# Two re-layouts around a depthwise convolution as SBUF-to-SBUF copies, and one LayerNorm subtraction on GpSimd

**Profiler page.** How to read it: one execution, slowest core, us unless ns; L and a number is a source line. 1 busy time by engine, 2 the same in 40 slices (tenths; PEclk the granted TensorE clock), 3 DMA queues, 4 the chain that set the end, 5 groups by cost and what they waited for, 6 DMA issues and landing times.

```text
span 929.6 us, 14762 instructions; the slowest of 8 cores (908.7 to 929.6 us)
## 1 busy us (share of the span) xinstructions
PE 847.6 (91%) x5040; PEld 833.2 (90%) x5040; DVE 414.8 (45%) x701; ACT 250.6 (27%) x509; POOL 211.9 (23%) x275
## 2 busy tenths in 40 slices
PE   3978988999999999898999999999679879999994
PEld 1768888999999999797999999999669879999994
DVE  1428586222221588857611222256576762232224
ACT  3212353110132332235311013233113541101122
POOL 1102124101141350303310114136012141111132
PEclk9978998999999999899899999999789999999998
DMA  9385765555755579588565575458965857577664
GB/s 242 98 277 176 207 229 181 181 176 170 223 190 185 156 220 293 181 229 269 181 213 167 157 246 192 153 160 246 260 165 134 286 172 236 185 208 268 214 196 133
DMA packets 78120, 187.22 MB, mean 201 GB/s; under 512 B 15952, under 2 KB 57552, under 8 KB 64336
## 3 DMA queue, kind: packets, MB, share of 16 engines
q0 software_dynamic: 25008, 149.17, 50.5%
q1 hardware_dynamic: 51408, 35.79, 13.7%
q10 hardware_dynamic: 1632, 1.31, 0.4%
HBM read 168.29 MB, written 18.68 MB: 201 GB/s over the span
## 4 chain that ended last, share of the span: by engine, by line
PE 78%; DMA 9%; DVE 6%; issue 3%; ACT 1%; SPq 1%; POOL 1%; DVEq 0%; ACTq 0%; POOLq 0%
PE ps L326 72%; PE ps L344 4%; DMA U_d<-ust 2%; DMA us_out<-us 2%; DMA wsl<-w 2%; DMA X<-xpT 1%; DVE hT L598 1%; DMA yfT<-VS_d 1%; DVE X L746 1%; DVE cw L618 1%; PE ps L316 1%; DVE X L605 1%; DMA usm<-us_out 1%; DVE yfT L618 1%; PE ps L357 1%
## 5 line engine op out<-in xcount | busy, mean ns | idle before, releaser
L326 PE MATMUL ps<-hT,wsl 128*128 128x384 f32 (+1 forms) x3072 | 522.1, 329 | 22.6 <-DVE us L640 9.0
L326 PEld LDWEIGHTS ps<-hT,wsl 128*128 128x128 f32 x3072 | 512.1, 190 | 29.3 <-issue 29.3
L326 PE MATMUL ps<-yfT,wsl 128*128 128x384 f32 (+1 forms) x1440 | 244.8, 331 | 1.3 <-DMA wsl<-w 0.8
L326 PEld LDWEIGHTS ps<-yfT,wsl 128*128 128x128 f32 x1440 | 243.1, 193 | 1.9 <-issue 1.9
L754 DVE TENSOR_TENSOR yfT<-ps,tmp 128x384 fp32r<-128x384 f32 (+1 forms) x132 | 70.6, 535 | 261.1 <-PE ps L326 261.0
L571 ACT ACTIVATE tmp<-ps 128x384 f32<-128x384 f32 (+1 forms) x132 | 62.3, 474 | 347.6 <-PE ps L326 345.7
L867 POOL DMA_DIRECT2D wsl<-w x107 | 58.4, 546 | 424.4 <-PE ps L326 411.8
L443 ACT ACTIVATE sq<-X 128x384 fp32r<-128x384 f32 (+1 forms) x144 | 70.4, 502 | 112.5 <-DVE X L760 59.2
L760 DVE TENSOR_TENSOR X<-X,ps 128x384 f32<-128x384 f32 x96 | 50.2, 529 | 93.2 <-PE ps L326 93.2
L598 DVE SCALAR_TENSOR_TENSOR hT<-X,par,bcr 128x384 fp32r<-128x384 f32 (+1 forms) x96 | 79.4, 867 | 24.3 <-ACT bcr L466 24.3
L900 POOL TENSOR_TENSOR acc<-acc,sq 128x384 f32<-128x384 f32 (+1 forms) x64 | 61.6, 971 | 26.8 <-ACT sq L443 25.7
(11 more groups left out here) (52 smaller groups left out, 336.4 us busy)
## 6 DMA issues: line engine op xcount, KB each, us to landing
wsl<-w POOLq DMA_DIRECT2D x107, 1024.0 KB, 6.3
wsl<-wd POOLq DMA_DIRECT2D x48, 704.0 KB, 5.1
X<-xpT SPq DMA_DIRECT2D x8, 768.0 KB, 17.1
ypT<-X SPq DMA_DIRECT2D x8, 768.0 KB, 9.7
U_d<-ust SPq DMA_DIRECT2D x8, 384.0 KB, 8.0
V_d<-cvo SPq DMA_DIRECT2D x8, 384.0 KB, 3.1
yfT<-V_d SPq DMA_DIRECT2D x8, 384.0 KB, 5.3
U<-U_d SPq DMA_DIRECT2D x4, 400.0 KB, 10.0
```

What stands on the lines that cost most here:

```text
L326: mm = e.matmul(ps[:, k, 0:n1 - n0], wsl[:, n % NSLOT, (kc * mw + m) * 128:(kc * mw + m + 1) * 128], src[:, kc, n0:n1], start=(kc == 0), s ...
```

**Timings so far.**

- time, median of 3 runs: 929.59 us
- the profiled execution's own time: 931.14 us
- span of the profiled core (core 1, the slowest): 929.6 us
- spans of the other seven cores: 908.7 to 918.2 us
- mean granted TensorE clock, core 1: 0.962
- PE (TensorE) busy: 847.6 us (91%)
- DVE (VectorE) busy: 414.8 us (45%)
- ACT (ScalarE) busy: 250.6 us (27%)
- POOL (GpSimd) busy: 211.9 us (23%)
- chain that ended last: PE, DMA, DVE: 78%, 9%, 6%

**Computes.**

```python
D_MODEL, SEQ, DEC_BATCH, DEC_SEQ = 1024, 2048, 128, 8
GROUP_W, K_A, K_B, D_FF = 512, 3, 31, 2816
def layer(x, hist_a, hist_b, ...):
    z = rmsnorm(x, g_mix) @ w_in                      # 1024 -> 5 * 512
    b_gate, c_gate, v, glu_val, glu_gate = jnp.split(z, 5, axis=-1)
    conv_a, new_a = causal_dwconv(c_gate * v, hist_a, conv_a_w)      # width 3
    y_a = b_gate * conv_a
    u_b = glu_val * jax.nn.sigmoid(glu_gate)
    conv_b, new_b = causal_dwconv(u_b, hist_b, conv_b_w)             # width 31
    y_b = jax.nn.silu(layernorm(conv_b + conv_b_bias, ln_b_g, ln_b_b))
    x = x + jnp.concatenate([y_a, y_b], axis=-1) @ w_out
    h2 = rmsnorm(x, g_ffn)
    f = jax.nn.silu(h2 @ w_gate) * (h2 @ w_up)
    x = x + f @ w_down
    return x, new_a, new_b
# outputs: rmsnorm(x, g_final) of prompt and sample, and the new histories
```

**Patch.** The two trips through HBM are replaced by copies inside SBUF. Each slab of u is moved in 16 copies, one for each phase p and each 32 channels q, from 32 partitions of `ust` to 32 partitions of `U4`; the convolution's output is moved to `cbT` in the same way. In the last group the decode columns have 16 copies of their own for each slab and each direction, so that this group issues 256 such copies, and each of the first two 128. The partition order of the convolution becomes (phase, channel), and the mask and taps follow. The last 8 columns of u are kept for the next group in `uth`. GpSimd builds two of the four convolution weight tiles of a slab where it built one, and does the subtraction of the mean in the LayerNorm, between its weight loads; VectorE did it before. The statistics of the second RMSNorm's first block, and the products behind them, come later in the order of the work. x and y lie in HBM in blocks, so that one partition's share of a load is contiguous there.

```diff
         U4 = sb("U4", [128, NU4, 4, HIST + 128 + NSEQ_S * SCOL], F32R)
-        ust = sb("ust", [128, NUS, TGMAX], F32R)
-        us32 = sb("us32", [128, 2, 128])
+        ust = sb("ust", [128, NUS, P, HIST + NMAX], F32R)
+        uth = sb("uth", [128, 4, P, HIST], F32R)
+        us32 = sb("us32", [128, 4, 128])
...
-                        if dc == 0 and bi:
+                        if dc == 2 and bi:
                             stat(g, "n2", 0)
...
-                    w.wait_ge(*after("v_st", *((g, j - 2) if j >= 2 else (g - 1, j + 2))))
+                    w.wait_ge(*after("cb_in", *((g, j - 2) if j >= 2 else (g - 1, j + 2))))
...
-                        if bi == 1 and dc == 0:
+                        if bi == 1 and dc == 3:
...
-                npr = min(n1, Tp) - n0
+                npr = (f1 - f0) * N
+                before = u_before(g, j)
+                if before is not None:
+                    w.wait_ge(*after("u4_in", *before))
+                    if before[0] == NG - 1:
+                        w.wait_ge(*after("nbp_out", before[1]))
+                slot = ust[:, u_slot(g, j), :, :]
+                if bi == 0:
+                    w.wait_ge(*after(*(("usave", g - 1, j) if g else ("u0",))))
+                    e.tensor_copy(slot[:, :, 0:HIST], uth[:, j, :, :]).then_inc(sem["uhist_done"], hit("uhist_done", ("uhist", g, j)))
                 w.wait_ge(*after("sig", g, j, bi))
                 w.wait_ge(*after("val", g, j, bi))
-                before = u_before(g, j)
-                if before is not None:
-                    w.wait_ge(*after("u_st", *before))
-                    if before[0] == NG - 1:
-                        w.wait_ge(*after("nbp_out", before[1]))
                 k, t = bank_of["val", g, j, bi], tmp_of["sig", g, j, bi]
                 ends = [("u", g, j, bi)] + ([("val_free", g, j, bi)] if n1 <= Tp else [])
-                e.tensor_tensor(ust[:, u_slot(g, j), n0:n0 + npr], ps[:, k, 0:npr], tmp[:, t, 0:npr], ALU.mult).then_inc(
+                e.tensor_tensor(slot[:, f0:f1, HIST:HIST + N], ps[:, k, 0:npr].rearrange("c (p n) -> c p n", n=N),
+                                tmp[:, t, 0:npr].rearrange("c (p n) -> c p n", n=N), ALU.mult).then_inc(
                     sem["u_done"], hit("u_done", *ends))
                 if n1 > Tp:
                     s0 = Tp - n0
-                    if j >= 2:
-                        w.wait_ge(*after("us_st", g, j - 2))
-                    e.tensor_tensor(us32[:, j % 2, :].rearrange("c (p k s) -> c k p s", p=P, k=2),
+                    e.tensor_tensor(us32[:, j, :].rearrange("c (p k s) -> c k p s", p=P, k=2),
                                     ps[:, k, s0:s0 + 128].rearrange("c (k p s) -> c k p s", p=P, k=2),
                                     tmp[:, t, s0:s0 + 128].rearrange("c (k p s) -> c k p s", p=P, k=2), ALU.mult).then_inc(
                         sem["us_done"], hit("us_done", ("us", g, j), ("val_free", g, j, bi)))
+                if bi == NB - 1 and g < NG - 1:
+                    w.wait_ge(*after("u", g, j, bi))
+                    w.wait_ge(*after("uhist", g, j))
+                    e.tensor_copy(uth[:, j, :, :], slot[:, :, N:N + HIST]).then_inc(sem["usave_done"], hit("usave_done", ("usave", g, j)))
...
-                if tmp_before[use] is not None:
-                    w.wait_ge(*after(*tmp_before[use]))
-                e.tensor_tensor(t, cbT[:, j, n0:n1], bcm[:, n0:n1], ALU.subtract).then_inc(
-                    sem["lnx_done"], hit("lnx_done", ("lnx", g, bi, j, 0)))
...
-                            for q in range(3):
+                            for q in range(2):
...
-                    if dc:
-                        apply_h(g, "n2", 0, dc - 1)
-                apply_h(g, "n2", 0, 7)
...
-            out = cw[q].rearrange("r m (c p) -> r m c p", p=P)
-            place = mask[:, :].rearrange("r (c p) -> r c p", p=P).unsqueeze(1).broadcast_to([128, NM, 32, P])
-            taps = wc[:, 4 * j + q, :, :].unsqueeze(2).broadcast_to([128, NM, 32, P])
+            out = cw[q].rearrange("r m (p c) -> r m p c", p=P)
+            place = mask[:, :].unsqueeze(1).unsqueeze(1).broadcast_to([128, NM, P, 32])
+            taps = wc[:, 4 * j + q, :, :].unsqueeze(3).broadcast_to([128, NM, P, 32])
...
+            def ln_center(g, bi, j):
+                n0, n1 = GROUPS[g][3][bi]
+                use = ("ln", g, bi, j)
+                if tmp_before[use] is not None:
+                    w.wait_ge(*after(*tmp_before[use]))
+                w.wait_ge(*after("cb_in", g, j))
+                w.wait_ge(*after("mean", g, bi))
+                e.tensor_tensor(tmp[:, tmp_of[use], 0:n1 - n0], cbT[:, j, n0:n1], bcm[:, n0:n1], ALU.subtract).then_inc(
+                    sem["lnc_done"], hit("lnc_done", ("lnx", g, bi, j, 0)))
...
-                build_conv_weights(g, 0, 3)
+                for q in (2, 3):
+                    build_conv_weights(g, 0, q)
...
-                            build_conv_weights(g, cj, 3)
+                            for q in (2, 3):
+                                build_conv_weights(g, cj, q)
...
-                for jj in range(2):
-                    ahead(slab_b(g, jj))
+                for j in range(4):
+                    ln_center(g, 0, j)
+                    if j % 2:
+                        ahead(slab_b(g, j // 2))
                 for bi in range(NB):
                     for dc in range(8):
+                        if bi == 0 and 1 <= dc <= 4:
+                            ln_center(g, 1, dc - 1)
...
-                        e.dma_start(out=X[:, s, d0:d0 + step, n0:m1], in_=xpv[:, d0:d0 + step, c0 + n0:c0 + m1]).then_inc(
+                        e.dma_start(out=X[:, s, d0:d0 + step, n0:n1], in_=x_d[:, at + d0 * n:at + (d0 + step) * n].rearrange("p (d t) -> p d t", t=n)).then_inc(
...
-            def store_u(g, j):
-                n0g, N, Ts = GROUPS[g][0:3]
-                name = "u_st%d" % j
-                for bi in range(NB):
-                    w.wait_ge(*after("u", g, j, bi))
-                e.dma_start(out=U_d[j].rearrange("(c p) n -> c p n", p=P)[:, :, n0g:n0g + N],
-                            in_=ust[:, u_slot(g, j), 0:P * N].rearrange("c (p n) -> c p n", n=N).bitcast(F32)).then_inc(sem[name], hit(name, ("u_st", g, j), by=16))
-                if g == NG - 1:
+
+            def move_u(g, j, bi):
+
+                N, Ts = GROUPS[g][1:3]
+                f0, f1 = phases(g, bi)
+                name = "u4_in%d" % u4_slot(g, j)
+                before = u4_before(g, j)
+                if before is not None:
+                    w.wait_ge(*after("conv", *before, 3))
+                w.wait_ge(*after("u", g, j, bi))
+                w.wait_ge(*after("uhist", g, j))
+                for p in range(f0, f1):
+                    for q in range(4):
+                        ends = [("u4_in", g, j)] if (p, q) == (P - 1, 3) else []
+                        e.dma_start(out=U4[32 * p:32 * p + 32, u4_slot(g, j), q, 0:HIST + N].bitcast(F32),
+                                    in_=ust[32 * q:32 * q + 32, u_slot(g, j), p, 0:HIST + N].bitcast(F32)).then_inc(sem[name], hit(name, *ends, by=16))
+                if Ts and bi == NB - 1:
                     e.dma_start(out=nbp_o.rearrange("c (j p n) -> c j p n", j=4, p=P)[:, j],
-                                in_=ust[:, u_slot(g, j), 0:P * N].rearrange("c (p n) -> c p n", n=N)[:, :, N - 8:N].bitcast(F32)).then_inc(
-                        sem["nbp_out"], hit("nbp_out", ("nbp_out", j), by=16))
-                if Ts:
+                                in_=ust[:, u_slot(g, j), :, N:N + HIST].bitcast(F32)).then_inc(
+                        sem["nbp_out%d" % j], hit("nbp_out%d" % j, ("nbp_out", j), by=16))
+                    w.wait_ge(*after("us", g, j))
+                    name = "usm_in%d" % j
+                    for p in range(P):
+                        for q in range(4):
+                            ends = [("usm_in", g, j)] if (p, q) == (P - 1, 3) else []
+                            e.dma_start(out=usm[32 * p:32 * p + 32, j, 32 * q:32 * q + 32],
+                                        in_=us32[32 * q:32 * q + 32, j, 32 * p:32 * p + 32]).then_inc(sem[name], hit(name, *ends, by=16))
                     name = "us_st%d" % j
-                    w.wait_ge(*after("us", g, j))
-                    e.dma_start(out=us_o[j].rearrange("(c p) x -> c (p x)", p=P), in_=us32[:, j % 2, :]).then_inc(
+                    e.dma_start(out=us_o[:, 128 * j:128 * j + 128], in_=us32[:, j, :]).then_inc(
                         sem[name], hit(name, ("us_st", g, j), by=16))
 
...
+            def move_cb(g, j):
+
+                N, Ts = GROUPS[g][1:3]
                 name = "cb_in%d" % j
-
+                for q in range(4):
+                    w.wait_ge(*after("convout", g, j, q))
+                    for p in range(P):
+                        ends = [("cb_in", g, j)] if (p, q) == (P - 1, 3) else []
+                        if Ts:
```

(167 more changed lines are left out.)

13 lines of the change are left out of this document (1 added, 12 removed).

**Predicted.** TensorE was taken to bound the kernel. 929.6 + 44 - 6.7 - 6 = 961 us, put at 955 us because some of core 1's excess over its neighbours goes too; range 908 to 985.

**Effect.** The edit cost 17.4% of the run time.

The changed kernel takes 1085.21 us (median of 4 runs, 1084.05 to 1086.65), against 927.13 us for the kernel before beside it (median of 4 runs, 918.57 to 1002.25): ratio 1.1742, 95% interval 1.1652 to 1.1832. Some executions of a kernel on this chip fall in a slower state with a lower granted clock on some cores, and the ratios here leave these out, so they are not the quotients of the medians. The prediction said 955 us and at most 985.

What follows compares the result with a forecast made beforehand.

Steps and rivals of the forecast that it cites:

- SyncE's issuing is what is added, and the third group pays for it: SyncE's queue: added copies cost issuing time; a third-group slab has 32 copies in each direction, 14 us.
- 0.43 us for a copy: SyncE: estimated issue time of one copy of 32 partitions, so a slab's 16 copies cost 7 us.
- 44 us in the third group: Third group: queued copies let the LayerNorm's sums begin near 768 us instead of 723.70, 44 us later.
- In the first two groups it roughly fits, so nothing: First two groups: 28 us of issuing for u and 28 for the output fit beside other work, counted as nothing.
- 6.7 us for a u buffer go with the trips through HBM: TensorE's single wait for a u buffer, 6.7 us, was to vanish with the trips through HBM.
- the 9.0 us for the decode part of u: TensorE's wait for u's decode part, held by a store: 9.0 us, to go, already counted inside the 44 us.
- 6 us back from the later statistics: Second RMSNorm: later statistics may give back about 6 of the 10.9 us TensorE waited for GpSimd's sum.
- VectorE's lighter load is off this path: VectorE: its lighter load is not on the path of the third group's delay, so no term was counted.

**Why the prediction was right in direction and wrong in size.**

**Main cause.** SyncE issues DMAs one after another, and for a copy of 32 partitions within SBUF the step is 0.63 us at best and 0.65 to 0.69 us on average. The change gives it 512 such copies to issue, 128 in each of the first two groups and 256 in the third. Its issuing is 29% of the chain that ended last, 314 of 1082.5 us, and was 1% before. That it is the issues and neither the bytes nor the route shows in the kernel before itself: with nothing of the change but 384 added copies of 32 partitions by 4 bytes, it took 1073.97 us against 918.85 us without them. With the changed kernel's re-layouts taken through HBM again in 5 DMAs a slab and direction instead of 16, the ratio to the kernel before fell from 1.174 to 1.040; with the same 16 copies, but a quarter of all of them on ScalarE's queue, the time fell from 1085.21 to 1018.73 us.

**"SyncE's issuing is what is added, and the third group pays for it": right.** The forecast took the direction from there, and also that the first convolution, the fourth slab's buffer and then the output's copies follow each other.

**"0.43 us for a copy": the step that failed.** The price came from issues of other forms, stores to HBM of 0.36 and 0.50 us and a load from HBM of 0.58 us, of 128 partitions each. No row of before showed a copy of 32 partitions within SBUF. It took at least 0.51 us, even after SyncE had stood idle for 11.7 us, and 0.59 us plus a gap of 0.04 us behind another. So two things were missed. One is the form: in the changed kernel with its re-layouts through HBM again, loads from HBM to 32 partitions stepped by 0.48 us back to back, less than the copies, though they moved more. The other is the wait ahead of the rows that were read: the load of u took 0.37 us in the kernel before and 0.57 us directly behind the added tiny copies. The rows of before that stood back to back (0.50 and 0.58 us) came nearer, but that they are near the copy's price is luck, since their form is another.

**"44 us in the third group": 104.6 us.** The sum has the right steps and two lengths that are too short. SyncE's part for u was to last 66 us (647 to 713) and lasted 94.4 (694.8 to 789.2 us), the output's 55 us and lasted 86.5 (789.3 to 875.8 us): together 60 us more, and 44 + 60 = 104. This is the price of a copy: the 256 copies took 170.5 us instead of 110. Eight small stores that the forecast did not price (5 us) and a shorter pause for the fourth slab's buffer (4.4 us, where the forecast had some 11) nearly cancel. The fit with 104.6 us is this close only against core 1 of the kernel before; by the medians of the eight cores the third group costs 113 us.

**"In the first two groups it roughly fits, so nothing": 24.0 and 22.4 us.** 64 copies of u and 64 of the output were taken as 56 us. They took SyncE 85 us of issuing in the first group, between 39.1 and 135.8 us with one pause of 11.7 us, and 86 us without such a pause in the second. The work beside it ended earlier, so an error of 0.23 us a copy, some 30 us a group, turned a term of zero into 46 us for the two. A term left out because it "fits" needs its margin worked out.

**"6.7 us for a u buffer go with the trips through HBM": they did not.** In the changed kernel TensorE still waits 6.3 us at the same place of the first group, and 8.3 to 11.7 us over the span, on every core: the buffer is now free only when its 16 copies have been issued and have landed. The 6.7 us and the 9.0 us for the decode part of u were also readings of one core; on the other seven cores of the kernel before they are at most 3.3 and 3.9 us.

**"6 us back from the later statistics": 1.6 us, not distinguishable from none.** Put into the kernel before alone, the new order has a ratio of 0.9983 (0.9951 to 1.0015). The wait for GpSimd's sum nearly goes, as forecast: on the eight cores of the kernel before it was 4.6 to 10.9 us, on three cores of this one 0.3 to 1.0 us. But the wait for the products rises, from 3.8 to 6.1 us before to 7.0 to 7.7 us. And the 10.9 us that the forecast used were the largest of the eight cores.

**"VectorE's lighter load is off this path": right, and the move costs a little.** The subtraction on GpSimd alone, in the kernel before, has a ratio of 1.0056 (1.0020 to 1.0093). Taking it back to VectorE, in the changed kernel with its re-layouts through HBM, changed nothing that can be measured (1.0401 and 1.0409).

**The clock was left out.** In the third group's stretch the mean granted clock is 0.68 against 0.88, and 403 matmuls take 72.7 us where 400 took 62.8. Over the span PE's busy time grows by 25.3 of the 152.9 us, the rest is idle time. The kernel before with the 384 tiny copies, where nothing else was changed, shows the same clock (0.898 to 0.909 over its cores, the changed kernel 0.903 to 0.910), so it came with the waits and isn't a second cause.

**Open.** The changed kernel with 5 DMAs a slab and direction is still 4% slower than the kernel before. By the medians of the eight cores it is 942 against 913 us, with 3, 7 and 17 us more in the three groups. Two of its cores, with a granted clock of 0.93 instead of 0.96, took 956.5 and 959.2 us; why isn't shown. It still has some 100 issues in the last group and SPq at 5% of the chain. How much of the 4% that is, and how much the second weight tile on GpSimd or the blocked x and y, wasn't tried.

**What to carry to other kernels.**

Count the DMAs that one queue has to issue in a stage, multiply by the step between issues that stand back to back, and compare that with the stage's length, before the bytes or the route are looked at. Here the step was 0.6 us or more for a copy of 32 partitions within SBUF, whether it moved 128 bytes (0.62 us) or 24 KB (0.63 us), and 0.48 us for a load from HBM to 32 partitions. So take it from rows of the same form (source, destination, partitions and pieces) with no wait ahead of them; where there is no such row, it has to be measured or given a wide range. A round trip through HBM in two large DMAs was much cheaper here than 16 direct copies, and where small copies can't be avoided, a second queue issues them at its own pace.

**What the runs showed of the hardware that was not expected.**

An issue on SyncE of a copy within SBUF takes nearly the same for 32 partitions by 4 bytes (median 575 ns) as for 32 partitions and 24 KB in all (591 ns). Issued by ScalarE the same copy takes 615 ns, with both queues at work. Behind an idle stretch the copy's issue is only a little shorter, 0.51 us. The form matters as much: a store of 128 partitions took 0.34 us with one piece in each partition and 0.52 us with four, after idle stretches of 3.8 and 10.6 us.

The Trainium skill, DMA: Bandwidth & Descriptors, section "Anatomy of one DMA — SWDGE (gpsimd) path", puts the fixed cost of a DMA at about 2.0 us, most of it completion, and the sequencer's dispatch at about 50 ns. That section describes DMAs issued by GpSimd. The first is near what the trace shows for SyncE's, where the output's copies land 1.8 us (median) after their issue. For the second, the trace of SyncE's queue has 591 ns for the whole issue, and the measurement decides.
